# Expert rows scaled by their gates on the way out and added in DRAM by the scatter

**Profiler page.** How to read it: one execution, slowest core, us unless ns; L and a number is a source line. 1 busy time by engine, 2 the same in 40 slices (tenths; PEclk the granted TensorE clock), 3 DMA queues, 4 the chain that set the end, 5 groups by cost and what they waited for, 6 DMA issues and landing times.

```text
span 1420.7 us, 14313 instructions
## 1 busy us (share of the span) xinstructions
PE 1287.3 (91%) x5897; PEld 583.3 (41%) x5897; DVE 447.6 (32%) x782; ACT 238.4 (17%) x332; POOL 112.5 (8%) x139
## 2 busy tenths in 40 slices
PE   5999899999988999999999999999978887888781
PEld 4665677766453333333333333333322222232220
DVE  2698211211253322314222222313223222223325
ACT  3111343320120111101110111101111111111111
POOL 0110100000000010000100110000100010000010
PEclk9999999999978999999999999999999999999996
DMA  9613602633755999999999999999999999999984
GB/s 334 241 60 131 248 1 99 257 151 145 281 204 222 427 425 425 426 427 425 426 427 424 425 424 423 426 426 425 425 425 427 426 424 424 425 426 425 426 324 147
DMA packets 62310, 478.73 MB, mean 337 GB/s; under 512 B 11321, under 2 KB 11449, under 8 KB 37515
## 3 DMA queue, kind: packets, MB, share of 16 engines
q1 hardware_dynamic: 51119, 463.81, 79.1%
q0 software_dynamic: 9584, 10.37, 2.1%
q10 hardware_dynamic: 1516, 3.23, 0.6%
HBM read 479.02 MB, written 21.04 MB: 352 GB/s over the span
## 4 chain that ended last, share of the span: by engine, by line
PE 66%; DMA 28%; DVE 3%; issue 1%; ACT 1%; SPq 0%; DVEq 0%; ACTq 0%
PE PS L1568 25%; PE PS L1242 15%; PE PS L1597 12%; DMA arena<-in_w_gu 10%; DMA ring<-in_w_dn 7%; DMA ring<-in_w_gu 5%; DMA arena<-in_w_dn 5%; PE PS L1188 4%; PE PS L1402 4%; PE PS L1444 2%; PE PS L1266 2%; DVE X L1169 1%; DMA arena<-in_norm_mix 1%; PE PS L1320 0%; PE PS L1485 0%
## 5 line engine op out<-in xcount | busy, mean ns | idle before, releaser
L1568 PE MATMUL PS<-ring,arena 128*64 128x512 f32 x1824 | 415.3, 608 | 43.7 <-DMA ring<-in_w_gu 38.8
L1568 PEld LDWEIGHTS PS<-ring,arena 128*64 128x64 f32 x1824 | 128.7, 139 | 310.8 <-issue 310.7
L1107 DVE TENSOR_TENSOR arena<-PS,XN 128x1024 f32<-128x1024 f32 x32 | 39.2, 1225 | 671.6 <-PE PS L1568 671.6
L1242 PE MATMUL PS<-arena,ring 128*128 128x320 f32 x768 | 215.1, 438 | 0.5 <-ACT arena L567 0.5
L1597 PE MATMUL PS<-ring,arena 128*64 128x512 f32 x880 | 197.1, 596 | 11.0 <-DMA ring<-in_w_dn 10.0
L1242 PEld LDWEIGHTS PS<-arena,ring 128*128 128x128 f32 x768 | 146.0, 192 | 61.3 <-issue 4.0
L1568 PE MATMUL PS<-arena 128*64 128x512 f32 x608 | 139.5, 607 | 15.4 <-DMA arena<-in_w_gu 15.0
L758 ACT ACTIVATE arena<-arena 128x1024 f32<-128x1024 f32 x32 | 33.8, 1057 | 677.4 <-DVE arena L1110 677.4
L507 POOL DMA_INDIRECT y_rows<-arena x64 | 63.9, 998 | 846.2 <-ACT arena L751 836.4
L1597 PEld LDWEIGHTS PS<-ring,arena 128*64 128x64 f32 x880 | 61.0, 137 | 130.1 <-issue 130.0
L1188 PE MATMUL PS<-ident,arena 128*128 128x128 f32 (+5 forms) x599 | 85.2, 284 | 9.6 <-DVE arena L1121 6.4
(11 more groups left out here) (181 smaller groups left out, 660.4 us busy)
## 6 DMA issues: line engine op xcount, KB each, us to landing
ring<-in_w_gu SPq DMA_DIRECT2D x96, 2048.0 KB, 29.1
ring<-in_w_dn SPq DMA_DIRECT2D x47, 2048.0 KB, 30.1
arena<-in_w_gu SPq DMA_DIRECT2D x31, 2048.0 KB, 29.5
arena<-in_w_dn SPq DMA_DIRECT2D x17, 2048.0 KB, 31.2
ring<-in_w_in SPq DMA_DIRECT2D x12, 2048.0 KB, 13.2
ring<-in_w_mem_kv SPq DMA_DIRECT2D x2, 2048.0 KB, 20.9
ring<-in_cache_mem_k SPq DMA_DIRECT2D x4, 1024.0 KB, 13.1
ring<-in_cache_mem_v SPq DMA_DIRECT2D x4, 1024.0 KB, 14.9
```

The source lines that it names most:

```text
L1107: nc.vector.tensor_tensor(gbuf[:], PS[:, 0:2, :], g_bias, ALU.add).then_inc(main["g_added"], 1)
L1242: last = mm(PS[:, j % 2, 0:T], w[:, k, m * P:(m + 1) * P], hT[:, k, :], start=k == 0, stop=k == KT - 1)
L1568: last = mm(PS[64 * h:64 * h + 64, 2 * g + b, :], xT[:, k, b * BLK:(b + 1) * BLK], (spare[kk] if m == BONUS else moe_ring(m, 2)[:, kk]) [: ...
```

**Starting point.**

- time, median of 3 runs: 1420.96 us (1420.25 to 1423.38)
- profiled execution: 1422.5 us, span 1420.7 us
- TensorE matmul busy: 1287.3 us, 91%
- VectorE, ScalarE, GpSimd busy: 447.6, 238.4, 112.5 us
- DMA moved: 478.73 MB
- hardware queue of SyncE (weights, loads): 463.81 MB, 79.1% of 16 engines
- software queue (gathers and scatters): 10.37 MB
- chain that ended last: PE 66%, DMA 28%, DVE 3%

**Task.**

```python
logits = jnp.dot(h, w_router) + b_router
top_v, top_e = lax.top_k(logits, TOP_K)          # 4 of 32
gate = jax.nn.softmax(top_v, axis=-1)
...
gu = xe @ w_gu[e] + b_gu[e]                      # 1024 -> 2048
gt, up = jnp.split(gu, 2, axis=-1)
gt = jnp.minimum(gt, 7.0)
up = jnp.clip(up, -7.0, 7.0)
act = gt * jax.nn.sigmoid(1.702 * gt) * (up + 1.0)
out = act @ w_dn[e] + b_dn[e]                    # 1024 -> 1024
...
y = jax.ops.segment_sum(out * slot_w[:, None], slot_tok, num_segments=t + 1)
x = x + y[:t]
...
y_prompt = rmsnorm(x, norm_final)                # y_sample likewise
```

**Change tried.**

`y_rows` shrinks to one row for each token. ScalarE stores the rows of `X` there while the norm ahead of the experts runs. The gates are put in the order of the experts' rows by twelve products of TensorE with the slot lists (`gate_table`), copied by VectorE, moved to the partition halves of `Zs` by four more products (`move_gates`) and copied to `ZG`. ScalarE's copy from PSUM becomes two copies, each with a scale of one value for each partition. The scatter has an addition as its compute operation. At the end there is one load of `y_rows` into `X`, after all scatters, and the bias products are added to it. The bias products move behind the last down product. Each engine loads the register with the largest count before its first window.

```diff
-    y_rows = nc.dram_tensor("y_rows", (TOPK * T, D), F32, kind="Internal").ap()
+    y_rows = nc.dram_tensor("y_rows", (T, D), F32, kind="Internal").ap()
...
-        for r in range(TOPK):
-            sp.wait_ge(main["scattered"], 32 * (NE - TOPK + r + 1))
-            sp.dma_start(yr(r)[:, 0:2, :], y_rows[r * T:r * T + 2 * P, :].rearrange("(t p) d -> p t d", p=P)) \
-                .then_inc(yr_in[r], 16)
-            sp.dma_start(yr(r)[0:ROWS[2], 2, :], y_rows[r * T + 2 * P:(r + 1) * T, :]).then_inc(yr_in[r], 16)
+        sp.wait_ge(main["scattered"], 32 * NE)
+        sp.dma_start(X[:, 0:2, :], y_rows[0:2 * P, :].rearrange("(t p) d -> p t d", p=P)).then_inc(y_in, 16)
+        sp.dma_start(X[0:ROWS[2], 2, :], y_rows[2 * P:T, :]).then_inc(y_in, 16)
...
         def scatter(v, e):
+            if v == 0 and e == 0:
+                pool.wait_ge(y_set, 48)
             pool.wait_ge(main["zs_ready"], NE * v + e + 1)
             for b in range(2):
                 nc.gpsimd.indirect_dma_start(
                     out=y_half, out_offset=bass.IndirectOffsetOnAxis(ap=ZI[min(v, 1)][:, b, e:e + 1], axis=0),
                     in_=Zs[:, b, :], in_offset=None,
-                    bounds_check=2 * TOPK * T - 1, oob_is_err=False).then_inc(main["scattered"], 16)
+                    bounds_check=2 * T - 1, oob_is_err=False, compute_op=ALU.add).then_inc(main["scattered"], 16)
...
             pool.wait_ge(main["zi_ready"], v + 1)
+            pool.wait_ge(main["gates_moved"], v + 1)
...
             act.dma_start(rows, XN[0:ROWS[tt], tt, :]).then_inc(h_out, 16)
+            act.dma_start(y_rows[tt * P:tt * P + ROWS[tt], :], X[0:ROWS[tt], tt, :]).then_inc(y_set, 16)
...
-            nc.scalar.activation(Zs[:], PS[:, 4:6, :], ACT.Copy).then_inc(main["zs_ready"], 1)
+            if e == 0:
+                act.wait_ge(main["zg_ready"], v + 1)
+            nc.scalar.activation(Zs[:, 0, :], PS[:, 4, :], ACT.Copy, scale=ZG[:, 0, e:e + 1])
+            nc.scalar.activation(Zs[:, 1, :], PS[:, 5, :], ACT.Copy, scale=ZG[:, 1, e:e + 1]).then_inc(main["zs_ready"], 1)
...
+        dve.wait_ge(main["xt_turned"], 1)
+        dve.wait_ge(h_out, 48)
         for tt in range(TT):
...
-            nc.vector.tensor_scalar(gates[0:r, tt, :], gsel[0:r, tt, :], gden[0:r, tt:tt + 1], None, ALU.mult)
+            nc.vector.tensor_scalar(gpick[0:r, tt], gpick[0:r, tt], gden[0:r, tt:tt + 1], None, ALU.mult)
...
+        def keep_gates(v):
+            dve.wait_ge(main["gates_moved"], v + 1)
+            nc.vector.tensor_copy(rowgate, PS[:, 4, 256:256 + NE]).then_inc(main["gates_kept"], 1)
+
+        def spread_gates(v):
+            dve.wait_ge(main["gates_spread"], v + 1)
+            nc.vector.tensor_copy(ZG[:], PS[:, 4, 320:320 + 2 * NE].rearrange("p (b e) -> p b e", b=2)) \
+                .then_inc(main["zg_ready"], 1)
...
+                if n == 1:
+                    keep_gates(0)
+                    spread_gates(0)
...
-        for r in range(TOPK):
-            j = TOPK - 1 - r
-            dve.wait_ge(yr_in[r], 32)
-            for tt in range(TT):
-                n = ROWS[tt]
-                if r:
-                    dve.wait_ge(summed, (r - 1) * TT + tt + 1)
-                nc.vector.scalar_tensor_tensor(X[0:n, tt, :], yr(r)[0:n, tt, :], gates[0:n, tt, j:j + 1], X[0:n, tt, :],
-                                               ALU.mult, ALU.add).then_inc(summed, 1)
+        dve.wait_ge(y_in, 32)
+        for tt in range(TT):
+            add_bias(tt)
...
+        def gate_table(v):
+            pe.wait_ge(dense_ready, 1)
+            pe.wait_ge(main["listed"], TT * (v + 1))
+            for tt in range(TT):
+                r = ROWS[tt]
+                for j in range(TOPK):
+                    last = mm(PS[:, 4, 256:256 + NE], slots[0:r, tt, j, :], gpick[0:r, tt, j, :],
+                              start=tt == 0 and j == 0, stop=tt == TT - 1 and j == TOPK - 1)
+            last.then_inc(main["gates_moved"], 1)
...
+                if n == 1:
+                    move_gates(0)
                 if e + 1 < NE:
                     turn_tokens(v, e + 1)
+                    if n == 0:
+                        gate_table(0)
...
+                    if e == 1:
+                        pe.wait_ge(main["zg_ready"], v + 1)
                     down(v, e - 1)
...
-            if v == 0:
-                bias_sum(1)
-                bias_sum(2)
...
         pe.nop()
+        for tt in range(TT):
+            bias_sum(tt)
```

More of the change, by code:

```diff
@@ L177, in program @@
     gden = view(9872, TT)
-    gates = view(9876, TT, TOPK)
     GD = view(9888, TT, NE)
@@ L181, in program @@
     rowdest = view(10112, NE)
+    rowgate = view(10144, NE)
+    ZG = view(19808, 2, NE)
     gbuf = view(10208, 2, 512)
@@ L192, in program @@
     GT = XN[:, 1, 0:T]
-    gpick = view(14816, TT, TOPK, NE)
+    gpick = XN[:, 1, T:T + TT * TOPK * NE].rearrange("p (t j e) -> p t j e", t=TT, j=TOPK)
     picks = view(19424, TT, TOPK, NE)
@@ L261, in program @@
     nffn_in, bias_in, h_out = (sem(s) for s in ("nffn_in", "bias_in", "h_out"))
-    gates_ready, summed = (sem(s) for s in ("gates_ready", "summed"))
+    gates_ready, summed, y_set, y_in = (sem(s) for s in ("gates_ready", "summed", "y_set", "y_in"))
     bdn_in, dense_ready, gt_done, gt_ready, bd_done, bd_added = (
         sem(s) for s in ("bdn_in", "dense_ready", "gt_done", "gt_ready", "bd_done", "bd_added"))
-    yr_in = [sem(f"yr_in{i}") for i in range(TOPK)]
     fin_in, fin_out = sem("fin_in"), sem("fin_out")
@@ L269, in program @@
              "prod", "act_ready", "ta_done", "actT_ready", "dn_done", "zs_ready", "scattered",
-             "shifted", "listed", "table_done", "tg_ready", "dest_ready", "moved", "zi_ready")
+             "gates_moved", "gates_spread", "zg_ready", "gates_kept", "shifted", "listed", "table_done", "tg_ready", "dest_ready", "moved", "zi_ready")
     main = {s: sem(s) for s in names}
@@ L311, in moe_loaded @@
         return loaded[s] if s < SLOTS else low_in[s - SLOTS]
-    def yr(r):
-        m = AT[(NE - 1, r)]
-        return moe_ring(m, 4)[:, 0:TT, :]
     normfin = moe_ring(AT[(NE - 1, 0)], 4)[:, TT, :]
@@ L469, in _ @@
                        allow_small_or_imprecise_dtypes=True)
-        nc.gpsimd.iota(worth[:, :, :, 1], [[2 * P, TT], [-2 * T, TOPK]], base=2 * T * (TOPK - 1) - SKIP,
-                       channel_multiplier=2, allow_small_or_imprecise_dtypes=True).then_inc(consts, 1)
+        nc.gpsimd.iota(worth[:, :, :, 1], [[2 * P, TT], [0, TOPK]], base=-SKIP, channel_multiplier=2,
+                       allow_small_or_imprecise_dtypes=True).then_inc(consts, 1)
         nc.gpsimd.memset(extA[:, :, 0:PADA], 0.0)
@@ L780, in _ @@
         act.dma_start(bdn[0:NE, :], a["b_dn"][0]).then_inc(bdn_in, 16)
-        window(0)
         act.wait_ge(cnt_ready, 1)
         most = act.value_load(maxi[0:1, 0:1], min_val=0, max_val=T)
+        window(0)
         def over_window(w):
@@ L803, in _ @@
             r = ROWS[tt]
-            act.wait_ge(summed, (TOPK - 1) * TT + tt + 1)
+            act.wait_ge(summed, tt + 1)
             link(nc.scalar.activation(gbuf[0:r].rearrange("p a b -> p (a b)"), X[0:r, tt, :], ACT.Square,
@@ L1122, in window @@
                     .then_inc(main["act_ready"], 1)
+                if n == 1:
+                    keep_gates(0)
+                    spread_gates(0)
         dve.wait_ge(h_out, 48)
         dve.wait_ge(bias_in, 64)
+        dve.wait_ge(cnt_ready, 1)
+        most = dve.value_load(maxi[0:1, 0:1], min_val=0, max_val=T)
         window(0)
@@ L1134, in add_bias @@
                 last = nc.vector.tensor_tensor(x, src, x, ALU.add)
-            last.then_inc(bd_added, 1)
-        for tt in range(TT):
[L1138 to L1142, removed]
+            last.then_inc(summed, 1)
         def over_window(w):
@@ L1151, in over_window @@
             row_list(w)
+            keep_gates(w)
+            spread_gates(w)
             window(w)
@@ L1502, in table_part, with move_gates @@
             return last
+        def gate_table(v):
[7 more added lines that the diff above has]
+            last.then_inc(main["gates_moved"], 1)
+        def move_gates(v):
+            pe.wait_ge(main["gates_kept"], v + 1)
+            for b in range(2):
+                for h in range(2):
+                    c = 320 + NE * b
+                    last = mm(PS[64 * h:64 * h + 64, 4, c:c + NE], ident[:, b * BLK:(b + 1) * BLK], rowgate,
+                              start=True, stop=True)
+            last.then_inc(main["gates_spread"], 1)
         def move_dest(v):
@@ L1621, in bias_sum @@
             if tt == 0:
-                pe.wait_ge(main["gu_read"], NE)
+                pe.wait_ge(gt_ready, 1)
                 pe.wait_ge(bdn_in, 16)
-            if tt == 2:
-                pe.wait_ge(main["actT_ready"], NE)
             for half in range(2):
@@ L1653, in window @@
                 turn_act(v, e)
-            if v == 0:
-                bias_sum(0)
```

(8 more changed lines are left out.)

**Effect.** New time over old: 1.0058, so slower.

The changed kernel takes 1429.66 us (median of 5 runs, 1426.69 to 1431.93) against 1420.25 us before (median of 5): a ratio of 1.0058, 95% interval 1.0041 to 1.0075. It is slower by 9.4 us, where 16 us were forecast.

A forecast was written before the change was run, and what follows sets the result against it. The prediction took the expert-weight stream, with full DMA engines, to bound the kernel where the change acts. It summed 1421 + 15 (scatters) + 3 (landings) - 2 (end) = 1437 us, 8 in 10 between 1421 and 1457.

The forecast's parts named there:

- The stream is limited by the DMA engines, and the additions about double the scatters' time (+15 us): In the expert-weight stream, DMA engines are full; adding rows in DRAM doubles the scatters' engine time, about +15 us.
- The extra stores, gate products and scaled copies hide: Residual-row store falls in DMA gaps before 470 us; products and copies hide beside the weight stream: little or no cost.
- Slower landings at the end cost about 3 us: At the end, two scatter landings stand on the path; slower accumulating landings add perhaps 3 us.
- The end gives back only 2 us: At the end, nine adds and three loads go, but last load and three adds stay: about 2 us returned.

**Why the prediction was wrong at the end and right in the stream.**

The changed kernel is 9.4 us slower (1420.25 to 1429.66 us). The main cause is that adding rows in DRAM takes more time of the DMA engines than writing them, in a stage where those engines are the limit. With the addition alone taken out of the changed kernel's scatter, and all else left, it took 1412.42 us instead of 1429.66, and the weight stream, from a load at about 400 us to its last, took 947.8 us instead of 961.7 (947.6 in the kernel before). Of the 14.1 us that the stream loses, 5.7 are hidden by a shorter end (from the issue of that last load to the last instruction, 71.7 us before and 65.9 after); the forecast had the end 1 us longer.

- **The stream is limited by the DMA engines, and the additions about double the scatters' time (+15 us): right.** The share was 1.01 before and after. The queue of gathers and scatters took 17.2 us more of all 16 engines, and the stream became 14.1 us longer. The forecast's 15 us for the scatters was an estimate from bytes; the rows bear it out. The two scatters of one expert took 0.46 us of 16 engines before and 0.99 us with the addition, 15 and 32 us for 32 experts. The Trainium skill, Collectives: The Full Stack, section Terms, puts a ReduceScatter, whose reduction reads two sources, at about half the pace of an AllGather, which copies. The trace agrees: the scatters' time grew 2.1 times, with 4096 more packets. What the packets are, and how the cost splits between reading the target and handling a packet, no run here shows.
- **The extra stores, gate products and scaled copies hide: right.** Without the addition the stream is within 0.2 us of that before, with all of them in it.
- **Slower landings at the end cost about 3 us: right in size, by luck.** The end with the addition was 65.9 us, without it 63.1, but hardly any of the 2.8 us is landing. In the full stream the landings did become slower, 12.1 us in the median of all scatters and not 8.9. But the end of the changed kernel had idle engines: from the end of the last transfer on GpSimd to the issue of the load that waits for it, it took 1.2 us with the addition and 1.1 us without, and ScalarE's last copy waited for its product, with the addition and without, and not for a scatter. The two transfers' times on GpSimd rose by 0.57 us each. Another 1.7 us is TensorE: sixteen products took 5.35 us and not 3.65, in a stretch whose granted clock fell to 0.5 of full, the 1.2 GHz level, after a wait of 2.1 us. The window of the changed kernel reads (granted clock third from the end):

```profile
1394.00:1396.00 2.00, 2.00 (x8) 0.56 (x6) 0.00 (x0) 0.00 (x0) 0.17 (x1) 0.50 0.25 50
```

As the same wait without the addition left the group at 3.65 us, the wait by itself does not explain it, and no run here shows what the addition has to do with it.
- **The end gives back only 2 us: this step failed.** Without the addition the end is 8.5 us shorter than before (71.7 to 63.1). The forecast took the last scatter, the last load and three adds as the path of the kernel before, so the nine other adds and three other loads seemed free. The chain of waits of the kernel before shows another path (start us, length us, what):

```profile
1389.82 1.92 PE PS L1628 x4
...
1391.77 1.05 DVE X L1134 x2
...
1395.36 3.38 issue
1398.73 1.34 DVE X L1169 x2
...
1401.13 2.53 DVE X L1169 x3
...
1408.31 4.09 DVE X L1169 x4
```

VectorE added the bias behind the last product, lost 3.4 us to nothing that the profile names, and then ran its twelve adds back to back from 1398.73 to 1413.16 us. No transfer stands in this chain. In the 3.4 us an instruction queue (q14) moved three packets, from 1396 to 1397 us, and none from 1390 to 1396 us, when a load filled the engines; whether VectorE was waiting for these is not shown. With nine adds left out of the kernel before, the end fell by 2.0 us (71.7 to 69.7) and the kernel took 1417.52 us; then the last load was the wait. That second path, which the forecast did have, was long for a reason that it did not have: the third rank's load, issued at 1390.62 us, filled the engines while the last scatter went out. Before, the windows read (share before the last number):

```profile
1392.00:1394.00 2.00, 0.73 (x4) 0.00 (x0) 1.99 (x4) 0.00 (x0) 1.22 (x2) 1.00 0.85 315
1394.00:1396.00 2.00, 0.00 (x0) 0.00 (x0) 0.35 (x1) 0.00 (x0) 0.75 (x1) 0.62 1.00 295
1396.00:1398.00 2.00, 0.00 (x0) 0.00 (x0) 0.00 (x0) 0.00 (x0) 0.00 (x0) 0.50 0.28 70
```

With three such loads, of 1.25 MB each, put back into the changed kernel, the end grew by 4.0 us and the kernel took 1432.83 us. So the change removed both paths at once. The rows of the kernel before and of the changed one without the addition show where the 8.5 us went: the second half of the last scatter landed 2.1 us after it began on GpSimd and not 7.2, and from the last load to the first sum of squares it took 7.9 us and not 9.9. That is 7.1 us; the remaining 1.4 us was not isolated. The two parts that the runs give, 2.0 and 4.0 us, come from different kernels and do not have to add up to the whole. The forecast put the end at +1 us (+3 and -2); it was -5.7 us. That difference of 6.7 us is nearly all of the 7.3 us by which the forecast of 1437 us was too high.

**What to carry to other kernels.**

Where the DMA engines are full, price an addition in DRAM by the engine time of the rows that it touches and not by its bytes: here the byte counts hardly moved and the time did. At the end of a kernel, follow the chain of waits before deciding which of two near-equal paths is the one; where a change removes work from both, what it returns is more than either alone suggests. The shorter end is worth something by itself: with a plain write in place of the addition the changed kernel was 0.5% faster than before, but it leaves the sum out, and no run here has the sum at that price.

**What the runs showed of the hardware that was not expected.**

- The addition in the transfer shows in the packets (9584 to 13680) and in the time (2.1% to 3.3% of the span of 16 engines), but not in the bytes read: the page's HBM reads fell from 479.02 to 475.08 MB, 3.94 MB, which is what the three loads had moved, and are 475.08 MB without the addition too.
- GpSimd spent 1.56 us on an indirect transfer with an addition and 0.99 us on one without. It had the time to spare: it was busy 11% of the span.
- An accumulating scatter into idle DMA engines landed soon: the load that waited for it was issued 2.7 us after its second half began on GpSimd, against 7.2 us for a plain one that shared the engines with a load of 1.25 MB and 2.1 us for a plain one into idle engines.
